# Attention stage: projections between the two heads' transposes, results taken ahead of rotations, one V half taken between two steps of the recurrent branch

## The edit

Three orders are altered; no instruction is added or taken away.

TensorE: the filling of a tile's first group moves from ahead of the first head's transposes to between them (and the values of the step before) and the second head's; that of the second group, where there is one, moves to between the second head's transposes of the first group and the first head's of the second. Scores of the next tile therefore stand directly ahead of the first head's transposes.

Vector Engine: take_out of the tile before moves to ahead of recip; stages 0 and 1 of a rotation follow each other, ahead of the second head's top in tiles of two groups; in tiles 0 to 2 some of the recurrent branch's steps move to the end of the tile, so that the V half of that tile is taken ahead of them.

ScalarE: the first exponential of the next tile (both, in a tile of one group) and the copies of V move to between the first head's and the second head's copy.

```
@@ TensorE
             for step, (n, gi) in enumerate(steps):
                 if gi == 0 and n + 1 < PAIRS:
                     scores(n + 1)
-                fill(n, gi)
                 transposes(n, gi, 0)
                 if step:
                     values(*steps[step - 1])
+                if gi == 0:
+                    fill(n, 0)
                 transposes(n, gi, 1)
+                if gi == 0 and groups(n) == 2:
+                    fill(n, 1)
@@ Vector Engine
+            B_STEPS = (((1, 0), (1, 1), (1, 2)), ((0, 0), (0, 1)), ((0, 3), (0, 4)))
+            B_LATE_STEPS = (((1, 3), (1, 4)), ((0, 2),), ())
             for n in range(PAIRS):
...
+                if n:
+                    take_out(n - 1)
                 recip(n)
                 if n < 3:
-                    for h, step_n in (((1, 0), (1, 1), (1, 2), (1, 3), (1, 4)), ((0, 0), (0, 1), (0, 2)), ((0, 3), (0, 4)))[n]:
+                    for h, step_n in B_STEPS[n]:
                         out_step(1, h, step_n)
-                if n == 0:
-                    take_part(0, Q1, (1,))
                 if n:
                     for target, part in parts_of(n - 1, groups(n - 1) - 1):
                         take_part(target, part, (2,))
                 for target, part in first_parts:
                     take_part(target, part, (0,))
+                    take_part(target, part, (1,))
                 if n == 0:
-                    take_part(0, Q1, (2,))
-                if n:
-                    take_out(n - 1)
-                if groups(n) == 2 and n + 1 < PAIRS:
-                    top(2 * n + 3)
-                for target, part in first_parts:
-                    take_part(target, part, (1,))
-                for target, part in second_parts:
-                    take_part(target, part, (0,))
-                    take_part(target, part, (1,))
+                    take_part(0, Q1, (1, 2))
                 if groups(n) == 2:
+                    if n + 1 < PAIRS:
+                        top(2 * n + 3)
                     for target, part in first_parts:
                         take_part(target, part, (2,))
+                    for target, part in second_parts:
+                        take_part(target, part, (0,))
+                        take_part(target, part, (1,))
+                if n < 3:
+                    for h, step_n in B_LATE_STEPS[n]:
+                        out_step(1, h, step_n)
@@ ScalarE
             for n in range(PAIRS):
+                take(n, 0, 0)
+                if n + 1 < PAIRS:
+                    exp(2 * n + 2)
+                    if groups(n) == 1:
+                        exp(2 * n + 3)
                 for gi in range(groups(n)):
                     for target, part in parts_of(n, gi):
                         if part == T0 or part == T1:
                             take_vn(target, part - T0)
-                    for h in range(2):
-                        take(n, gi, h)
-                    if gi == 0 and n + 1 < PAIRS:
-                        exp(2 * n + 2)
-                if n + 1 < PAIRS:
-                    exp(2 * n + 3)
+                take(n, 0, 1)
+                if groups(n) == 2:
+                    take(n, 1, 0)
+                    take(n, 1, 1)
+                    if n + 1 < PAIRS:
+                        exp(2 * n + 3)
```

## What the kernel has to compute

```
z = h @ w_in                                    # one projection, split into qa, ka, va and the recurrent branch's parts
qa, ka = partial_rope(qa), partial_rope(ka)     # 8 heads of 64, 16 of the 64 columns rotated
oa = dilated_attention(qa, ka, va)              # softmax over a union of three dilated windows
ob = gla(qb, kb, vb, log_a)                     # recurrent branch, 4 heads
ob = rms_norm(ob) * silu(rb)
h = h + concat(oa, ob) @ w_out
```

## Where the time went without the edit

| | |
|---|---|
| median of 3 runs | 2145.39 us (2144.12 to 2146.19) |
| profiled execution | 2148.89 us, of which the span 2147.1 us |
| TensorE, Vector, ScalarE, GpSimd busy | 98%, 69%, 41%, 41% of the span |
| attention stage | about 242 to 496 us of the span |
| TensorE busy, 242 to 275 | 25.84 of 33.00 us, mean granted clock 0.90 |
| TensorE busy, 275 to 316 | 39.84 of 41.00 us |
| TensorE busy, 443 to 496 | 46.79 of 53.00 us |

### One profiled run, no edit

How to read it: one execution, slowest core, us unless ns; L and a number is a source line. 1 busy time by engine, 2 the same in 40 slices (tenths; PEclk the granted TensorE clock), 3 DMA queues, 4 the chain that set the end, 5 groups by cost and what they waited for, 6 DMA issues and landing times.

```text
span 2147.1 us, 26169 instructions
## 1 busy us (share of the span) xinstructions
PE 2103.5 (98%) x10190; PEld 1710.9 (80%) x10190; DVE 1486.9 (69%) x1663; ACT 877.8 (41%) x1122; POOL 882.1 (41%) x459
## 2 busy tenths in 40 slices
PE   8999899999999999999999999999999999999997
PEld 5878677767788888888888888888788888888886
DVE  6659865573796767767798803337967767686987
ACT  4231234352554444445344431025544444444444
POOL 4323211122387776772000333433776777730000
PEclk9999999999999999999999999999999999999999
DMA  4111000003322222214986111113222222239872
GB/s 167 40 30 40 30 21 21 21 21 118 118 82 86 89 89 85 82 70 159 389 297 252 59 40 40 43 46 128 79 88 79 81 76 89 89 107 378 311 282 79
DMA packets 95100, 236.10 MB, mean 110 GB/s; under 512 B 10082, under 2 KB 12419, under 8 KB 94979
## 3 DMA queue, kind: packets, MB, share of 16 engines
q1 hardware_dynamic: 93106, 229.70, 30.0%
q10 hardware_dynamic: 1872, 4.74, 0.6%
HBM read 198.75 MB, written 35.65 MB: 109 GB/s over the span
## 4 chain that ended last, share of the span: by engine, by line
PE 85%; DVE 9%; ACT 2%; issue 2%; DMA 2%; SPq 0%; DVEq 0%; ACTq 0%
PE ps L1214 12%; PE ps L1216 11%; PE ps L1215 11%; PE ps L1248 6%; PE ps L1250 6%; PE ps L1251 6%; PE ps L809 5%; PE ps L812 5%; PE ps L815 5%; PE ps L1019 2%; PE ps L1021 2%; PE ps L1020 2%; DMA d_ring<-g_kept 2%; PE ps L1100 1%; PE ps L1120 1%
## 5 line engine op out<-in xcount | busy, mean ns | idle before, releaser
L594 POOL TENSOR_TENSOR w_hi<-w_raw,ones 128x1024 fp32r<-128x1024 f32 x56 | 112.6, 2011 | 776.4 <-PE ps L815 235.6
L1214 PE MATMUL ps<-t_hi,w_hi 128*128 128x512 f32 x672 | 263.9, 393 | 1.9 <-ACT snap L2323 1.5
L1216 PE MATMUL ps<-t_hi,w_lo 128*128 128x512 f32 x672 | 261.7, 389 | 0.0
L1215 PE MATMUL ps<-t_lo,w_hi 128*128 128x512 f32 x672 | 261.6, 389 | 0.0
L1248 PE MATMUL ps<-d_hi 128*128 128x512 f32 (+1 forms) x640 | 244.7, 382 | 0.9 <-DVE d_lo L1910 0.7
L1251 PE MATMUL ps<-d_hi,d_lo 128*128 128x512 f32 (+1 forms) x640 | 243.9, 381 | 0.0
L1250 PE MATMUL ps<-d_lo,d_hi 128*128 128x512 f32 (+1 forms) x640 | 243.9, 381 | 0.0
L640 POOL TENSOR_TENSOR w_lo<-w_sum,w_hi 128x1024 fp32r<-128x1024 f32 x84 | 232.7, 2780 | 23.9 <-ACT w_hi L2326 23.9
L640 POOL TENSOR_TENSOR w_lo<-w_raw,w_hi 128x1024 fp32r<-128x1024 f32 x84 | 158.4, 1885 | 175.3 <-ACT w_hi L2326 157.5
L1214 PE MATMUL ps<-act_hi,w_hi 128*128 128x512 f32 x504 | 196.2, 389 | 0.7 <-POOL w_lo L640 0.7
L1215 PE MATMUL ps<-act_lo,w_hi 128*128 128x512 f32 x504 | 196.1, 389 | 0.0
(11 more groups left out here) (307 smaller groups left out, 4530.7 us busy)
## 6 DMA issues: line engine op xcount, KB each, us to landing
w_raw<-w_up SPq DMA_DIRECT2D x44, 1024.0 KB, 4.9
d_ring<-w_dn SPq DMA_DIRECT2D x146, 256.0 KB, 7.8
d_ring<-g_kept SPq DMA_DIRECT2D x124, 256.0 KB, 9.3
g_kept<-gst SPq DMA_DIRECT2D x44, 512.0 KB, 2.6
w_raw<-w_in SPq DMA_DIRECT2D x24, 512.0 KB, 3.6
chain_a<-g_kept SPq DMA_DIRECT2D x44, 256.0 KB, 8.9
x_kept<-x SPq DMA_DIRECT2D x16, 512.0 KB, 8.6
x<-x_kept SPq DMA_DIRECT2D x16, 512.0 KB, 10.2
```

The lines of the kernel that those rows point to most:

```text
L594: pool.tensor_tensor(w_hi[:, slot, :], w_raw[:, parity, :], ones[:, 0:1].to_broadcast([P, 1024]), ALU.mult).then_inc(s_whi, 1)
L1214: pe.matmul(out, wh, bh, start=(fresh and j == 0), stop=False, skip_group_check=True)
L1215: pe.matmul(out, wh, bl, start=False, stop=False, skip_group_check=True)
L1216: ins = pe.matmul(out, wl, bh, start=False, stop=(j == 3), skip_group_check=True)
```

## On the chip

New time over old: 1.0014, so close to no change.

The changed kernel takes 2149.53 us (median of 20 runs, 2147.62 to 2153.42), the kernel before 2145.99 (20 runs). The ratio is 1.0014, with a 95% interval of 1.0008 to 1.0021: slower by 3.0 us, 1.7 to 4.5 (the two medians are 3.5 apart). Forecast was slower by 1.8, at 2147.2 us; 2149.53 lies at the upper edge of the forecast's own range of 2145.5 to 2149.5 and within the wide one of 2140.4 to 2151.0. By the prediction's own bounds (slower above 2149.7) that is no change, to which it gave 0.61.

A forecast was written before the change was run, and what follows sets the result against it. TensorE, busy 98% of the span, was taken as the bound. Terms 2.2 + 2.2 - 1.0 - 1.9 - 0.6 - 3.2 + 0.5 = -1.8, so 2147.2 us; own range 2145.5 to 2149.5, wide range 2140.4 to 2151.0.

The forecast's parts named there:

- V (2.2 forecast, 2.0 measured): Tile 1: V taken 1.0 us earlier, and 1.17 us of the wait filled by transposes and values; gain 2.2 us.
- The second step: Tile 1, recurrent branch on the Vector Engine: a 3.25 us step hanging on GpSimd's split, so only the 1.22 step leaves.
- The clock fell again, as chosen: Tile 1: a remaining 4.2 us wait again drops TensorE's clock to 1.2 GHz; no gain booked of the 2.3 us.
- the first rival: Tile 1: the shorter wait leaves the clock at 2.4 GHz, 2.3 us more won, 2144.9 us; chance 0.20.
- Projections between the transposes: Tiles 5 to 22: projection pieces between two heads' transposes remove waits of 0.41, 0.19 and 0.36 us; gain 2.2 us.
- Short next scores: Tiles 7, 8, 15, 16, 23: short scores leave the first head's transposes waiting, some 0.2 us each; loss 1.0 us.
- Copy behind the exponential: ScalarE, tiles 6 and 14: second head's copy waits for a late minimum, 1.5 us lost each, net 0.94; loss 1.9.
- Rotations: Vector Engine: rotation's sum and cast delay minima, 2.4 us in tile 23, 0.6 in tile 21; loss 3.2 in all.
- The last pair of heads: Tiles 24 to 31: waits mostly end chains keeping their length; gain 0.5 us, bounds loss of 3 and gain of 1.5.
- The new waits don't come: Minima and rotations arrive in time, so waits of 3.0, 0.6 and 3.2 us stay away: 2140.4 us; chance 0.17.
- A split blocks the last pair: Tile 30: output operand's low part, asked for after GpSimd's split starts, blocks; 3.3 us in all, 2150.5 us; chance 0.26.
- not above 7: Tiles 28 to 31: TensorE's waits together above 7 us would show the split rival.

The follow-up runs named there:

- e1: Changed kernel with tiles 24 to 31 in the old order on all three engines: 2149.83 us, ratio 1.0017 to the kernel before.
- e2: Changed kernel with the second head's minimum again ahead of the rotation's sum and cast in two-group tiles: 2147.41 us, ratio 1.0006 to the kernel before.
- e3: Changed kernel with ScalarE's second-head copy ahead of the next tile's exponential in two-group tiles: 2146.07 us, ratio 1.0001 to the kernel before.
- e5: Changed kernel with eight useless matmuls on TensorE in tile 27's wait for the last rotated queries: 2148.80 us, ratio 1.0015 to the kernel before.
- e4: Changed kernel with tile 1's V half taken ahead of all three recurrent-branch steps: 2143.66 us, ratio 0.9991 to the kernel before.
- e10: Changed kernel with eighteen useless matmuls on TensorE in tile 1's wait for the V half: 2146.86 us, ratio 1.0006 to the kernel before.
- e7: Changed kernel with all losing places mended as in e6, but tiles 24 to 31 in the old order on all engines: 2135.37 us, ratio 0.9951.
- e6: Changed kernel with e2, e3, e4 together, old filling order in tiles 8, 16, 24, 25, and tile 18's V copies ahead of exponentials: 2135.73 us, ratio 0.9957.
- e9: e6 with tile 25's old Vector Engine order (rotation before result) and tile 29's reciprocals taken in tile 28: 2132.67 us, ratio 0.9942 to the kernel before.

## Afterwards

### Why the prediction was right, and where not

**V (2.2 forecast, 2.0 measured).** The second step hung on GpSimd's split as said, and V was taken behind it. Vector Engine and GpSimd of the changed kernel, tile 1:

```profile
256.69 3.25 DVE L1565 TENSOR_TENSOR b_st<-b_st,b_kd 128x1024 f32<-128x1024 f32 x1
259.86 0.68 DVE L1622 TENSOR_TENSOR a_vt<-ps,rstd 128x512 f32<-128x512 f32 x1
```

```profile
255.52 3.33 POOL L597 TENSOR_TENSOR w_lo<-w_raw,w_hi 128x1024 fp32r<-128x1024 f32 x1
```

The clock fell again, as chosen; the first rival is out. That 2.0 lies so near 2.2 is in part chance: in the four other traces with this order and the wait unfilled (e1, e2, e3, e5) the same stretch is 1.7 to 3.0 shorter than before's, as the fall comes at another moment or is shorter (261.4 to 264.8 in e2). e4 shows what the part missed: the steps ahead of V were in its way, and not the split itself. Beside the split V takes 0.68 in e4, as alone in the earlier trace rows. It starts 0.08 ahead of the split's second half there; but the minimum of the earlier trace rows, which also reads PSUM, takes 0.42 in the middle of a split, as at 435.60 with GpSimd idle.

**Projections between the transposes.** The pieces of 0.41 and 0.36 are gone: the way shortens by 0.44, 0.40 and 0.44 between the scores of tiles 6 and 7, 10 and 11, 14 and 15. Pieces of 0.19 are found in tiles 7 and 15 now. Short next scores cost 0.5 between the scores of tiles 8 and 10, and again between 16 and 18: 1.0 in all, as forecast.

**Copy behind the exponential.** 1.36 and 1.37 against 1.5, and e3 takes them away. The step that failed begins here: the cost was summed for tiles 6 and 14 only. In tile 29 the same order meets a minimum that is late for another reason, the split of an output operand that GpSimd holds up. Vector Engine, ScalarE and GpSimd of the changed kernel, tile 29:

```profile
472.32 2.39 DVE L1697 TENSOR_TENSOR act_lo<-oT,act_hi 128x1024 fp32r<-128x1024 f32 x1 [1.36 <-ACT act_hi L2225]
474.64 1.08 DVE L1663 CUSTOM_DVE_ANT_0 a_s<-ps,lmul 128x896 f32<-128x896 f32 x1
```

```profile
475.76 1.04 ACT L2210 ACTIVATE a_s<-a_s,tiny 128x896 f32<-128x896 f32 x1 [2.04 <-DVE tiny L1663]
...
476.80 0.57 ACT L2221 ACTIVATE a_pt<-ps 128x512 f32<-128x512 f32 x1
```

```profile
471.74 1.89 POOL L594 TENSOR_TENSOR w_hi<-w_raw,ones 128x1024 fp32r<-128x1024 f32 x1 [31.80 <-PE ps L1087]
```

The low part ends at 474.71, 1.08 behind GpSimd's end at 473.63. It took as long before (2.39 at 472.97), but the copy stood ahead of the exponential then.

**Rotations.** 0.81 and 2.31 against 0.6 and 2.4; e2 takes both away.

**The last pair of heads: the mis-sized term.** Forecast a gain of 0.5, with a loss of 3 as a bound; measured a loss of 2.8. By the traces it is the sum of five. The order with the copy first gains 1.4 (e3). The copy behind the exponential costs 0.6 in tile 29 (tile 30's scores to tile 31's) and 1.0 in tile 30 (from there to the end), both by e5, where no fall comes in this stretch, against e3. The falls of the clock behind tiles 27's and 29's waits cost 1.6 (tile 28's scores to 29's, after against e10, which has the same order and no fall there) and 1.0 (tile 30's scores to the end, after against e5). -1.4 + 0.6 + 1.0 + 1.6 + 1.0 = 2.8. So two steps were wrong. The waits were taken to "mostly end chains that keep their length": tiles 29 and 30 show one that does not, and so does the last query rotation. Its first stage starts 9.07 us behind tile 25's scores instead of 7.87, as the projection now stands behind transposes and values, and tile 28's scores, which wait 2.00 for it, come 0.7 later. And a wait of about 2 us got no price beyond its own length, though the prediction itself foresaw one of 2.4. Without the falls of the last pair the change would lose 2.2 by the trace. That this lies near the 1.8 forecast is partly luck: the costs in tiles 29 and 30, which the sum lacked, stand against a gain that it had too small.

The prediction's first paragraph also counts four entries of waits in the stage, some 14 us; there are seven, 17.0 us in all. The three it left out are 1.2 us for the output operand's low parts, 1.1 for tile 1's minimum and 0.8 for an exponential.

Whether a fall comes differs between executions of the same instructions. In this stage, in the traces of all kernels, unfilled waits of 4.1 us and more had half clock in them or behind them in six of six; single waits of 1.5 to 2.4 us were followed by it in 10 of 20; shorter ones never. As an estimate from that count, after's three such waits cost some 2 us in the mean (3 by one half by 1.0 to 1.6), and before's one of 1.55, which a fall followed in one of its three traces (before, e1, e7), some 0.5. The change then loses 2.2 + 2.0 - 0.5 = 3.7 us on the way, within the timed 1.7 to 4.5; by the same count e1 would gain only some 0.9 on after, less than its runs can tell. The timed executions agree that the clock varies: of the changed kernel's twenty, the five with a mean granted clock of 0.997 took 2147.62 to 2147.86 us, the fifteen with 0.994 or 0.995 took 2148.19 to 2153.42. What decides on a fall in the single case stays open.

**The rivals.** "The new waits don't come" is out: all came. "A split blocks the last pair" came in its condition, and in about a third of its price. In tile 30 the low part was asked for at 479.23, now behind the start of GpSimd's second half at 478.88, and took 3.08 instead of 1.40:

```profile
479.23 3.08 DVE L1697 TENSOR_TENSOR act_lo<-oT,act_hi 128x1024 fp32r<-128x1024 f32 x1
```

```profile
478.88 2.35 POOL L597 TENSOR_TENSOR w_lo<-w_raw,w_hi 128x1024 fp32r<-128x1024 f32 x1
```

It ends at 482.31, 1.08 behind GpSimd's end at 481.23; at 469.74, with GpSimd idle, it takes 1.22. That agrees with the rule of the Trainium skill ("SBUF — State Buffer", Who interferes with whom) that the one who issues first holds the shared ports for a whole instruction. In this execution TensorE, at half clock, sent the next scores only at 480.75, and the minimum behind the split still waited 0.26 us for them. In e5 and e10, where the clock is up there, the split is what counts: the exponential waits for that minimum, the copy stands behind the exponential, and TensorE waits 1.2 us. Vector Engine, GpSimd, ScalarE and TensorE of e5:

```profile
478.98 3.27 DVE L1701 TENSOR_TENSOR act_lo<-oT,act_hi 128x1024 fp32r<-128x1024 f32 x1
```

```profile
478.78 2.38 POOL L597 TENSOR_TENSOR w_lo<-w_raw,w_hi 128x1024 fp32r<-128x1024 f32 x1
```

```profile
483.42 1.15 ACT L2214 ACTIVATE a_s<-a_s,tiny 128x1024 f32<-128x1024 f32 x1 [1.27 <-DVE tiny L1667]
```

```profile
485.29 0.52 PE L1104 MATMUL ps<-cst,a_s 128*128 128x128 f32 x3 [1.17 <-ACT a_pt L2225]
```

This is the 1.0 of tile 30 in the sum above, of the 3.3 that the rival gave. In e3, with the copy first, the low part is asked for 0.91 ahead of the split's second half and takes 1.92. TensorE's waits from tile 28's scores on are 3.8 us in after and 4.6 in e5, not above 7.

### What to carry to other kernels

Where an engine works in order, an instruction that comes to stand behind another one takes over that one's worst wait. Look for all places with the same order, above all those where what the other one waits for is late for a reason of its own (here the low part of an operand, held up by GpSimd), and price the move there and not where it is easiest to see. An order that is good in one kind of step can lose in another; e6 to e9 keep the new order where filling hides the wait and the old one where it doesn't, and gain 0.4% to 0.6% where the change as a whole lost 0.14%. Judge such a change by a stretch of the trace between two fixed instructions, since the rest of a profiled execution can differ by more than the effect.

### What the hardware showed that was not expected

In the attention stage a wait of 1.5 to 2.4 us of TensorE was followed by half clock in 10 of 20 cases, and not in other executions of the same instructions. The fall came 0.0 to 1.6 us after TensorE had gone on: 457.00 to 459.00 in after (0.54, TensorE busy for 2.00 of 2.00). It cost 1.0 to 1.6 us beyond the wait, and 3.1 where it lasted from 452.5 to 459.3 in e2 (tile 28's scores to 29's, against e10). Useless matmuls in the wait of tile 1 kept the clock at 1.00 and won 2.5 us.

A wait is not the only thing that a fall can follow. At a place that no edit touches, between 1225 and 1248 us, eight of the twelve traces have half clock and four (after, e4, e5, e10) do not. No wait of TensorE over 0.2 us stands in the 40 us ahead of it; just ahead of it run sixteen matmuls of one column each (L1340). TensorE of the kernel before, and the window behind it:

```profile
1239.44 1.94 PE L1340 MATMUL ps<-ones,rstd 1*128 1x1 f32 x16
```

```profile
1242.00:1244.00 2.00, 2.00 (x8) 1.56 (x7) 0.71 (x1) 1.94 (x5) 0.00 (x0) 0.63 0.00 0
```

That these small matmuls bring it about was not tested.
